# Score products of the differential group taken from 32 rows of the queries at two row positions, without padded copies

### Which function is being tuned?

```python
def _diff_attn(q, q_pos, k, v, k_pos, lam):
    slopes = _alibi_slopes(H_DIFF)
    logits = jnp.einsum('bthnd,bshnd->bnhts', q, k).astype(jnp.float32) * DIFF_QK ** -0.5
    dist = jnp.abs(q_pos[:, None] - k_pos[None, :]).astype(jnp.float32)
    allowed = _chunk(k_pos)[None, :] <= _chunk(q_pos)[:, None]
    logits = jnp.where(allowed, logits - slopes[:, None, None] * dist, -jnp.inf)
    p = jax.nn.softmax(logits, axis=-1)
    w = p[:, 0] - lam * p[:, 1]
    return jnp.einsum('bhts,bshd->bthd', w.astype(v.dtype), v)
```

### What was edited?

The queries of group C are read where they lie. A map's product runs over its own 32 rows of queries and keys, so the two maps of a unit use two row positions of the array. A unit waits for both score banks, then issues the two products one behind the other (for the sample frames first the two over cached keys, then the two over new keys). The `pad` steps of group C and the second clearing of the slots are gone, and the bias table of the first head is made at the step `qk` of the first unit in GpSimd's program, without the wait for the end of the stick-breaking group. Groups A and B are as before.

```diff
--- before.py
+++ after.py
@@ -114,11 +114,11 @@
             m = next(ada, None) if i % 4 == 0 and units[0][0] == "a" else None
             if m is not None:
                 s.append(("ada", m))
-            if i == 0:
+            if i == 0 and units[0][0] == "a":
                 s.extend([("pad",) + units[0], ("pad",) + units[1]])
             if i < n:
                 s.append(("qk",) + units[i])
-                if i + 2 < n:
+                if i + 2 < n and units[0][0] == "a":
                     s.append(("pad",) + units[i + 2])
                 s.append(("max",) + units[i])
             if m is not None:
@@ -815,13 +815,11 @@
             def pad(key):
 
                 g, h, t = key
-                if key in (("a", 0, 1), ("c", 0, 0)):
-                    if g == "c":
-                        pool.wait_ge(av_done, len(stick_no))
-                    pool.wait_ge(proj_taken, 2 * (12 if g == "a" else N_IN))
-                    after_last(pad_cleared, 1 if g == "a" else 3)
+                if key == ("a", 0, 1):
+                    pool.wait_ge(proj_taken, 2 * 12)
+                    after_last(pad_cleared, 1)
                     nc.gpsimd.memset(q_pad[:, :, :], 0.0).then_inc(pad_cleared, 1)
-                    pool.wait_ge(pad_cleared, 1 if g == "a" else 3)
+                    pool.wait_ge(pad_cleared, 1)
                 if key == ("b", 0, 3):
                     for u in range(H_A):
                         qk.wait_taken(pool, ("a", u, 0, 0))
@@ -865,7 +863,7 @@
                     load_cache("b")
                 if step == ("cache", "c", 0):
                     load_cache("c")
-                if step == ("pad", "c", 0, 0):
+                if step == ("qk", "c", 0, 0):
                     qk.wait_full(pool, ("b", H_B - 1, 0))
                     table(0)
                 if step[0:2] == ("max", "c") and step[3] == 2 and step[2] < H_C - 1:
@@ -1403,13 +1401,28 @@
                     if (g, h, t) == ("c", 0, 0):
                         wait_cached("c")
                         pe.wait_ge(proj_taken, 2 * N_IN)
-                    for m in range(1 if g == "a" else 2):
-                        k = key + (m,)
+                    if g == "a":
+                        k = key + (0,)
                         pe.wait_ge(padded, pad_no[k] + 1)
                         qk.wait_free(pe, k)
                         b = qk.bank(k)
-                        key_products(score_bank[b], pad_slot(key, m)[:, 0:tokens(t)[1]], feat(SLOT["k" + g] + h // 2),
+                        key_products(score_bank[b], pad_slot(key, 0)[:, 0:tokens(t)[1]], feat(SLOT["ka"] + h // 2),
                                      cache_t[:, cache_slot(g), h // 2, :], t).then_inc(qk_full[b], 1)
+                    else:
+                        c0, rows = tokens(t)
+                        q_at, k_at = feat(SLOT["qc"] + h // 2), feat(SLOT["kc"] + h // 2)
+                        for m in range(2):
+                            qk.wait_free(pe, key + (m,))
+                        if t == 4:
+                            for m in range(2):
+                                b, r = qk.bank(key + (m,)), pad_rows(key, m)
+                                mm(score_bank[b][0:rows, 0:PAST], q_at[r, c0:c0 + rows],
+                                   cache_t[r, cache_slot(g), h // 2, :], start=True, stop=True)
+                        for m in range(2):
+                            b, r = qk.bank(key + (m,)), pad_rows(key, m)
+                            k0, k1, to = (0, keys(t), 0) if t < 4 else (N_PROMPT, NT, PAST)
+                            mm(score_bank[b][0:rows, to:to + k1 - k0], q_at[r, c0:c0 + rows], k_at[r, k0:k1],
+                               start=True, stop=True).then_inc(qk_full[b], 1)
                 elif kind == "pt":
                     g, h, t = key
                     rows, n, u = tokens(t)[1], keys(t), unit_no[key]
```

### What does the profiler show before the change?

One profiled execution on the slowest core, in us unless ns is written; L12 is line 12 of the kernel. 1 busy time (PEld: TensorE's weight loads), 2 busy tenths in 40 slices (PEclk: granted clock), 3 DMA queues, 4 the chain that ended last, 5 costly groups with the idle time before them and its releaser, 6 DMA issues.

```text
span 1419.5 us, 20838 instructions
## 1 busy us (share of the span) xinstructions
PE 1164.8 (82%) x7378; PEld 913.0 (64%) x7378; DVE 651.7 (46%) x1445; ACT 438.9 (31%) x970; POOL 617.5 (44%) x673
## 2 busy tenths in 40 slices
PE   5699998989898888887688888888888888888800
PEld 2598886867645557885576676666666676766600
DVE  3518861233365773465256544444441222222478
ACT  1633332333444673374022121122221222222111
POOL 3133333332202530102655556665654556666662
PEclk9899999998999899988799999999998999999955
DMA  8623347445100003311599999999997995222795
GB/s 276 201 82 80 88 128 246 129 132 163 47 1 1 16 1 110 144 64 56 173 348 336 360 365 329 345 367 350 352 362 281 356 333 171 90 90 75 240 297 167
DMA packets 133062, 275.08 MB, mean 194 GB/s; under 512 B 25916, under 2 KB 66040, under 8 KB 132704
## 3 DMA queue, kind: packets, MB, share of 16 engines
q1 hardware_dynamic: 90736, 169.66, 35.7%
q0 software_dynamic: 27968, 52.18, 11.5%
q10 hardware_dynamic: 14256, 51.91, 9.1%
HBM read 280.50 MB, written 63.85 MB: 243 GB/s over the span
## 4 chain that ended last, share of the span: by engine, by line
PE 56%; another core or an unknown queue 13%; DVE 9%; DMA 7%; issue 7%; ACT 5%; POOL 1%; ACTq 0%; DVEq 0%; SPq 0%; POOLq 0%
PE bank L1680 16%; PE bank L1691 7%; PE bank L1239 6%; PE bank L1241 6%; PE bank L1240 6%; PE bank L1365 3%; DMA w_stage<-in_w_ada 2%; PE bank L1441 2%; DVE acc L2150 2%; DMA out_rows<-out_stage 2%; DVE x_t L2044 2%; DMA got<-out_rows,y_index 1%; PE bank L1265 1%; PE bank L1485 1%
## 5 line engine op out<-in xcount | busy, mean ns | idle before, releaser
L1680 PEld LDWEIGHTS bank<-x_t,w_gu 128*128 128x128 f32 x3168 | 391.1, 200 | 155.5 <-issue 112.9
L1680 PE MATMUL bank<-x_t,w_gu 128*128 128x128 f32 x3168 | 405.6, 285 | 92.0 <-issue 45.7
L893 POOL DMA_INDIRECT x_slots<-h_rows,x_index x256 | 256.2, 1001 | 234.3 <-DVE x_t L2044 98.2
L1208 ACT COPY out_stage<-bank 128x512 f32<-128x512 f32 x198 | 112.7, 587 | 334.1 <-remote 205.6
L2052 DVE TENSOR_TENSOR hid<-sg,bank 128x128 f32<-128x128 f32 x99 | 28.4, 287 | 402.0 <-remote 261.7
L1691 PE MATMUL bank<-w_d,hid 128*128 128x512 f32 x396 | 194.5, 605 | 10.7 <-issue 8.1
L1239 PE MATMUL bank<-h_hi,w_hi 128*128 128x288 f32 x608 | 185.2, 305 | 5.3 <-DVE w_lo L572 2.2
L1240 PE MATMUL bank<-h_lo,w_hi 128*128 128x288 f32 x608 | 181.5, 299 | 0.0
L1241 PE MATMUL bank<-h_hi,w_lo 128*128 128x288 f32 x608 | 181.5, 298 | 0.0
L893 POOL DMA_INDIRECT x_slots<-h_rows,more_index x140 | 140.1, 1000 | 86.4 <-DVE x_t L2044 49.4
L572 POOL TENSOR_TENSOR w_lo<-w_stage,w_hi 128x1024 fp32r<-128x1024 f32 x31 | 74.6, 2406 | 135.3 <-ACT w_hi L953 135.1
(11 more groups left out here) (315 smaller groups left out, 1421.5 us busy)
## 6 DMA issues: line engine op xcount, KB each, us to landing
w_gu<-in_w_e_gate SPq DMA_DIRECT2D x99, 512.0 KB
w_gu<-in_w_e_up SPq DMA_DIRECT2D x99, 512.0 KB
w_d<-in_w_e_down SPq DMA_DIRECT2D x99, 512.0 KB
out_rows<-out_stage ACTq DMA_DIRECT2D x99, 512.0 KB
w_stage<-in_w_ada SPq DMA_DIRECT2D x48, 512.0 KB, 6.1
w_stage<-in_w_in SPq DMA_DIRECT2D x29, 512.0 KB, 4.2
w_stage<-in_w_out SPq DMA_DIRECT2D x8, 512.0 KB, 4.1
x_slots<-h_rows,x_index POOLq DMA_INDIRECT x256
```

The lines of the kernel that those rows point to most:

```text
L893: nc.gpsimd.indirect_dma_start(x_slots[:, n % 3, QUARTER * g:QUARTER * g + QUARTER], None, quarters, bass.IndirectOffsetOnAxis(ap=index[:, ...
L1208: nc.scalar.copy(out_stage[:, n % 2, 512 * c:512 * c + 512], bank[4 + 2 * (n % 2) + c][:, :])\
L1680: ins = mm(to, w_gu[:, s, m, k, :], x[:, :, k, :], start=(k == 0), stop=(k == KD - 1))
```

### What were the times without the change?

| | |
|---|---|
| time, median of 3 runs | 1413.16 us (1410.29 to 1426.97) |
| the profiled execution: time, span | 1421.2 us, 1419.5 us |
| PE busy over the span | 1164.8 us (82%) |
| DVE busy | 651.7 us (46%) |
| POOL busy | 617.5 us (44%) |
| ACT busy | 438.9 us (31%) |
| mean granted clock of TensorE | 0.927 |

### What did the forecast say?

In the differential group the engines take turns, PE first with DVE close behind. Savings of 2.8 (start), 8 (overlap) and 1.5 us (no copies), some 12 us, led to 1401 us, range 1391 to 1412.

### Did it help?

New time over old: 1.0084, so slower.

The kernel became slower: 1429.99 us against 1419.79, 19 runs each (1421.55 to 1438.95 against 1408.09 to 1430.59), a ratio of 1.0084 with a 95% interval of 1.006 to 1.0108. The forecast was 1401 us, with a range of 1391 to 1412. It started from 1413.16 us, the median of the three runs known then; over 19 runs the kernel before stands 6.6 us higher, so its saving of 12.3 us would have led to 1407.5 us. Of the 29 us by which the forecast missed, 22.5 lie in the effect of the change and 6.5 in the starting point.

What follows compares the result with a forecast made beforehand.

Steps and rivals of the forecast that it cites:

- start: Differential group's beginning: first products start near 446 us, the bias table is made earlier, DVE starts near 446.5; gain 2.8 us.
- overlap: Middle of the differential group: the two maps' products run at once, taking nearly half off the score products; about 8 us.
- no copies beside VectorE: Middle of the differential group: POOL no longer makes copies beside DVE; 1 to 2 us, summed as 1.5.
- the 8 us for the overlap: Differential group: part of DVE's 12.9 us wait for score products that faster PE returns before DVE binds; about 8 us.
- The rival: Differential group: 32-row products do not overlap, full-width back-to-back products lower the clock, start's 2.8 us lost; 1418 us, no separate chance.

### Why was the prediction wrong?

**The step that failed: the clock was taken as it stood.** The sum took three savings (start, overlap, no copies beside VectorE) and no cost, because TensorE's granted clock in the middle of the differential group was 1.00 in the profile before. The products that it leant on for the overlap, two of 64 rows beside each other in the indexer, fill all 128 rows together, and the clock beside them was 1.00 (182.8 to 187.5 us). The main cause of the outcome is that score products over 32 rows, two at a time, keep only 64 of the array's 128 rows at work, and the granted clock then falls to 0.50 (1.2 GHz) near the group's start and stays there until 550 us, behind its last score products, though TensorE is busy 97% of the time from 470 to 550 us. With the score products over all 128 rows and everything else as after the change, the clock was 1.00 from 470 to 530 us, the group took 92.4 us instead of 111.4, and the kernel ran at 0.995 of the time before instead of 1.0084. It is not the overlap that lowers the clock: 32-row products at one position, one behind the other, also ran at 0.50, and that kernel took 1459.71 us (1.0303 of before). The forecast also counted from a median 6.6 us below that of 19 runs; that explains part of the miss in time, not its direction.

**The overlap was forecast rightly, its effect was not.** The step was that the two maps' products run at once, as two of 64 rows do. Two maps of 256 columns, four records, take 1.23 us at half clock and took 1.13 serially at full clock: the factor of nearly two is there, and the clock gives it back on these products. On all others of the group, transposes and value products, half clock is a plain loss: eight records of value products went from 1.09 to 1.97 us.

**Most of the 8 us for the overlap would probably not have come at full clock either.** The prediction took them from the 12.9 us that VectorE had waited for score products. With the first map's product over rows 0 to 63 and the second's over rows 64 to 127, both run at once and fill the array. VectorE then waited 11.0 us for score products, against 11.4 with 128 rows one behind the other, and TensorE's weight loads waited 29.9 us for VectorE's joined maps instead of 18.7. In the one head that had a clock of 1.00 in both kernels, overlap shortened TensorE's work by 2.3 us and the head by 0.1 (14.25 and 14.36 us), where the forecast needed 1.3 us per head. The groups took 95.0 and 92.4 us, at mean clocks of 0.83 and 0.96, and the kernels stood at 0.996 and 0.995; the other heads differ in clock, so the overlap's worth over the whole group at full clock is not measured. The Trainium skill, "TensorEngine Tiling (Array Packing)", section "PSUM Bottleneck", says that row packing leaves the reading of the banks as it is: "Tiling speeds up TensorE but not PSUM evacuation". The traces agree: reading the score banks is VectorE's work here, and one read of 128 rows by 512 columns took 689 ns after the change and 692 before.

**The start was right.** It was to bring 2.8 us, because neither the clearing of the slots nor the first copies stand ahead of the products any more. VectorE's first operation on the group's scores came 1.6 us after the last products of the stick-breaking group began, and 4.6 us before: 2.9 us gained for 2.8 forecast, lost again in the slow group.

**For the copies beside VectorE no gain shows.** The forecast was 2.8 us for the start and 1.5 because GpSimd no longer makes padded copies beside VectorE. With 128 rows, neither cleared slots nor copies, the group is 7.9 us shorter than before and the kernel about 7 us faster, but the heads at full clock are not. From one head's first read of sample-frame scores to the next head's, two heads in a row, before:

```profile
508.04:521.10 13.06, 12.43 (x65) 7.88 (x66) 10.02 (x36) 10.22 (x33) 4.71 (x11) 1.00 0.00 0
521.10:535.40 14.30, 11.83 (x67) 7.33 (x65) 11.20 (x37) 10.22 (x34) 2.29 (x6) 1.00 0.01 2
```

and with 128 rows and no copies:

```profile
498.66:512.38 13.72, 12.87 (x68) 8.17 (x69) 10.15 (x37) 10.21 (x33) 1.74 (x1) 1.00 0.00 0
512.38:526.74 14.36, 11.40 (x63) 7.04 (x63) 11.26 (x37) 10.27 (x35) 0.00 (x0) 1.00 0.01 2
```

These two heads took 27.4 us before and 28.1 us without copies. The order of TensorE's waits differs between the two kernels as well, so a small gain from the copies can be hidden in this. The 7.9 us lie further ahead, at the start and in the stretches where the clock dips: over 450 to 490 us it was 0.69 and 0.83 before, 0.83 and 1.00 without the copies. Why the dips are fewer was not separated by a run.

**The rival had the right quantity and the wrong sign of its cause.** It said that 32-row products do not overlap and that full-width products back to back lower the clock, and it put the time at 1418 us without a term for that clock. They overlap, and here full-row products are what keeps the clock up: one at a time, 128 rows gave 1.00 from 470 to 530 us, 64 rows 0.50 to 0.83, 32 rows 0.50. The zeros of the padded copies do no harm in this: before, 96 of the 128 query rows of each product were zero, and the clock was 1.00.

The Trainium skill, "TensorE: Matmul & The Clock Gate", section "Part 1: The HAM clock gate", describes a gate set by how busy TensorE has been, with two levels, half and full. The traces agree on the two levels. If busy means busy in the profile, they differ: with 32-row products, TensorE busy 18.6 to 20.0 us of 20, the clock stood at 0.50, and with 128 rows, busy 15.8 to 17.8 us, it stood at 1.00. Here the measurement decides: how much of the array works counts as well.

### What carries over to other kernels?

Before giving a product fewer rows, look at what holds TensorE's clock in that stage: padding with zeros to 128 rows costs the same columns and kept the clock here, and a half-filled array can halve the speed of everything around it, though the profile calls it fully busy. Packing products beside each other kept more of the clock here where together they filled all rows, and before counting its gain, ask whether the engine that reads the banks has time to spare. Read the granted clock by stretch before and after any such change; the busy share alone hides it.

### What was not expected of the hardware?

- A granted clock of 0.50 for 80 us on end (470 to 550 us) under a TensorE that was busy 97% of that time (77.3 us).
- A graded effect of rows at equal columns, one product at a time: 128, 64, 32 rows gave a group of 92.4, 121.7, 136.2 us, at mean clocks of 0.96, 0.65 and 0.53.
- Two products of 64 rows beside each other had a mean clock of 0.83 in the group, one at a time 0.65: the shape of the single product alone does not decide.
- A fall from 1.00 to 0.50 (455 to 460 us, 32 rows at one position) with no idle time of TensorE in the 15 us ahead of it.
- A kernel that sits between (32 rows with extra full-row products) spread over 26 us from run to run, 1409.67 to 1435.39; ten runs with 128 rows spread over 15, and 19 of the kernel before over 17.
